# V turned token-major on VectorE in the RWKV scan, and a phase's semaphores cleared inside the next phase

### Which function is being tuned?

```python
def _rwkv7_scan(r, decay, k, v, kk, a, reverse):
    # S (B, H, N_v, N_k): S_t = S_{t-1} (diag(w_t) - kk_t^T (a_t * kk_t)) + v_t^T k_t ; y_t = S_t r_t
    def step(S, inp):
        r_t, w_t, k_t, v_t, kk_t, a_t = inp
        sa = jnp.einsum('bhij,bhj->bhi', S, -kk_t)
        S = (S * w_t[:, :, None, :] + sa[..., None] * (kk_t * a_t)[:, :, None, :]
             + v_t[..., None] * k_t[:, :, None, :])
        y = jnp.einsum('bhij,bhj->bhi', S, r_t)
        return S, y
    ...
y = (_rwkv7_scan(rH, dec_f, k2, vH, kk, aH, reverse=False)
     + _rwkv7_scan(rH, dec_b, k2, vH, kk, aH, reverse=True))
```

### What does the change do?

V is turned with b and k. VectorE gets a second transpose per lane and step, of V's 128x256 columns of the pack as they were loaded, and the block copies of GpSimd and ScalarE take three arrays instead of two. The identity matmuls, their PSUM use, the copy out and the waits on them are gone; `right_side` waits for the row copies. The tile `rows` grows by V, which had lain in the spare half of `main_acc`. Apart from this, the block that cleared a phase's semaphores is gone from every phase: `Memory` hands them to `Retired`, the next phase's SyncE stream clears them first thing, and they are given back for reuse when that phase ends. One clearing block is left at the very end.

```diff
+class Retired:
+    def __init__(self):
+        self.waiting, self.cleared = [], []
+    def clear(self, sp):
+        ids, runs = sorted(n for nums, _ in self.waiting for n in nums), []
...
+        for run in runs:
+            sp.sem_clear(run)
+        self.cleared += self.waiting
+        self.waiting = []
+    def release(self):
+        for _, held in self.cleared:
+            held.close()
+        self.cleared = []
 class Memory:
-    def clear_semaphores(self):
-        if self.sems:
...
-            with self.nc.Block() as block:
-                @block.sync
-                def _(sp):
-                    for run in runs:
-                        sp.sem_clear(run)
+    def retire(self):
+        self.retired.release()
+        self.retired.waiting.append((self.nums, self.held))
...
         @block.sync
         def _(sp):
+            retired.clear(sp)
...
-        bk_t = [spare[:, (2 * KT + 4 * d) * P:(2 * KT + 4 * d + 4) * P].rearrange("p (j q t) -> p j q t", j=2, q=4) for d in range(2)]
+        BKV = 12 * C
+        bkv_t = [spare[:, 2 * KT * P + d * BKV:2 * KT * P + (d + 1) * BKV].rearrange("p (j q t) -> p j q t", j=3, q=4) for d in range(2)]
-        rows = per_slot("rows", [P, 2, 4, C])
-        v_rows = [[spare[:, (3 * KT + 4 * d + 2 * u) * P:(3 * KT + 4 * d + 2 * u + 2) * P].rearrange("p (q t) -> p q t", q=4) for u in range(2)] for d in range(2)]
+        rows = per_slot("rows", [P, 3, 4, C])
+        v_rows = [[r[:, 2] for r in rows[d]] for d in range(2)]
...
# gpsimd
-                            nc.gpsimd.tensor_copy(rows[d][slot(m, d)][quadrant(s, x), :, :, part(x)], bk_t[d][quadrant(s, x), :, :, part(x)]).then_inc(rows_kept[d], 1)
+                            nc.gpsimd.tensor_copy(rows[d][slot(m, d)][quadrant(s, x), :, :, part(x)], bkv_t[d][quadrant(s, x), :, :, part(x)]).then_inc(rows_kept[d], 1)
...
# tensor
-            def turn_v(m):
...
-                    for q in QS:
-                        for s in HEADS:
-                            mm = pe.matmul(halves(YB)[rows_of(s), d, q], pack[d][slot(m, d)][rows_of(s), q, V_COL:V_COL + C], stack_ident[rows_of(s)],
-                                           start=True, stop=True)
-                    mm.then_inc(v_turned[d], 1)
...
             def right_side(m, d):
                 i = nth(m, d)
                 pe.wait_ge(kr_set[d], i + 1)
-                pe.wait_ge(v_set[d], i + 1)
+                pe.wait_ge(rows_set[d], 4 * (i + 1))
+                pe.wait_ge(rows_kept[d], 4 * (i + 1))
...
                 for d in lanes(m):
                     last_level(m, d)
-                turn_v(m + 1)
...
# scalar
-                    nc.scalar.copy(rows[d][slot(m, d)][quadrant(s, 1 - x), :, :, part(x)], bk_t[d][quadrant(s, x), :, :, part(1 - x)]).then_inc(rows_set[d], 1)
-            def v_out(m):
...
-                    nc.scalar.copy(v_rows[d][slot(m, d)], halves(YB)[:, d]).then_inc(v_set[d], 1)
+                    nc.scalar.copy(rows[d][slot(m, d)][quadrant(s, 1 - x), :, :, part(x)], bkv_t[d][quadrant(s, x), :, :, part(1 - x)]).then_inc(rows_set[d], 1)
...
# vector, turn(m), at the end of step m - 1
                 for d in lanes(m):
                     i = nth(m, d)
                     dve.wait_ge(made_bk[d], 2 * (i + 1))
+                    dve.wait_ge(loaded[slot(m, d)][d], 2 * loads(m, d))
...
-                    nc.vector.transpose(bk_t[d].rearrange("p j q t -> p (j q t)"), bk[d][:].rearrange("p j q t -> p (j q t)")).then_inc(turned[d], 1)
+                    nc.vector.transpose(bkv_t[d][:, 0:2].rearrange("p j q t -> p (j q t)"), bk[d][:].rearrange("p j q t -> p (j q t)")).then_inc(turned[d], 1)
+                    nc.vector.transpose(bkv_t[d][:, 2], pack[d][slot(m, d)][:, :, V_COL:V_COL + C]).then_inc(turned[d], 1)
```

More of the change, by code:

```diff
@@ L92, with __init__ @@
 LOG_EXP, SIGMOIDS, SILU = "natural_log_exp_and_others", "sigmoid_and_others", "silu_and_others"
-class Memory:
-    def __init__(self, nc, ctx, tag):
-        self.nc, self.ctx, self.tag, self.sems = nc, ctx, tag, []
-        ctx.callback(self.clear_semaphores)
-    def clear_semaphores(self):
-        if self.sems:
[L104 to L109, removed]
-            with self.nc.Block() as block:
-                @block.sync
-                def _(sp):
-                    for run in runs:
-                        sp.sem_clear(run)
+class Retired:
[3 more added lines that the diff above has]
+        ids, runs = sorted(n for nums, _ in self.waiting for n in nums), []
+        for i in ids:
+            if runs and runs[-1].stop == i:
+                runs[-1] = range(runs[-1].start, i + 1)
+            else:
+                runs.append(range(i, i + 1))
+        for run in runs:
[6 more added lines that the diff above has]
+        self.cleared = []
+class Memory:
+    def __init__(self, nc, ctx, tag, retired):
+        self.nc, self.ctx, self.tag, self.nums, self.held, self.retired = nc, ctx, tag, [], ExitStack(), retired
+        ctx.callback(self.retire)
+    def retire(self):
+        self.retired.release()
+        self.retired.waiting.append((self.nums, self.held))
     def sb(self, name, shape, dt=F32):
@@ L122, in sem @@
     def sem(self, name):
-        s = self.ctx.enter_context(self.nc.semaphore(f"{self.tag}_{name}"))
-        self.sems.append(s)
+        s = self.held.enter_context(self.nc.semaphore(f"{self.tag}_{name}"))
+        self.nums.append(s.num)
         return s
@@ L140, in under @@
     with ExitStack() as short:
-        exact = Memory(m.nc, short, m.tag + "_exact").sb(name, shape)
+        exact = Memory(m.nc, short, m.tag + "_exact", m.retired).sb(name, shape)
     return exact, m.sb(name, shape, F32R)
@@ L152, in nth_product, with ffn1_phase @@
     return N_PRODUCTS * f + (i if f else FIRST_ORDER.index(i)) + 1
-def ffn1_phase(nc, a, x_h, x_l, x_f, acc, vecs, place, mean_ones):
+def ffn1_phase(nc, retired, a, x_h, x_l, x_f, acc, vecs, place, mean_ones):
     with ExitStack() as ctx:
-        m = Memory(nc, ctx, "ffn")
+        m = Memory(nc, ctx, "ffn", retired)
         HALF_K, HALF_T, NP = KT // 2, T // 2, N_PRODUCTS
@@ L601, with norm_phase @@
 EXPANDED = {P_11: (0, 1), P_12: (2, 3, 4), P_6: (5, 6, 7), P_5: (8, 9, 10), P_7: (11, 12, 13), P_3: (14, 15), P_4: ()}
-def norm_phase(nc, tag, acc, ones, vecs, gain, bias, steps, width, scale=1.0, xh=None, xl=None,
+def norm_phase(nc, retired, tag, acc, ones, vecs, gain, bias, steps, width, scale=1.0, xh=None, xl=None,
                out=None, ends=None, resid=None, eps=LN_EPS, starts=None, fillers=(0, 0), ahead=None, values=None, load_tables=False, ps=None):
     with ExitStack() as ctx:
-        m = Memory(nc, ctx, tag)
+        m = Memory(nc, ctx, tag, retired)
         squares, rstd = m.sb("squares", [P, 2, KT, width]), m.sb("rstd", [P, 2, width])
@@ L846, in _ @@
                 nc.gpsimd.tensor_copy(resid[:, 0:HALF], acc[:, 0:HALF, OWN]).then_inc(resid_kept, 1)
-        if starts is not None:
-            @block.sync
-            def _(sp):
+        @block.sync
+        def _(sp):
+            retired.clear(sp)
+            if starts is not None:
                 starts(sp)
-        if out is not None:
-            @block.sync
-            def _(sp):
+            if out is not None:
                 out_d, stored = out
@@ L953, in add_bias, with linear_phase @@
         inst.then_inc(done, 1)
-def linear_phase(nc, tag, tiles, x, mode, dest, scale=1.0, starts=None, unbiased=None, ahead=SplitTiles.AHEAD, ps=None):
+def linear_phase(nc, retired, tag, tiles, x, mode, dest, scale=1.0, starts=None, unbiased=None, ahead=SplitTiles.AHEAD, ps=None):
     SLOTS, N = tiles.SLOTS, KT
     with ExitStack() as ctx:
-        m = Memory(nc, ctx, tag)
+        m = Memory(nc, ctx, tag, retired)
         ps = m.psum() if ps is None else ps
@@ L1020, in _, with rwkv_in_phase @@
                 add(n)
-def rwkv_in_phase(nc, a, xh, xl, acc, weights, gate_low, place, keep, vecs, kk_b, kk_b_stored, stored, pack_d, extra, gate, bonus, head_ones, g):
+def rwkv_in_phase(nc, retired, a, xh, xl, acc, weights, gate_low, place, keep, vecs, kk_b, kk_b_stored, stored, pack_d, extra, gate, bonus, head_ones, g):
     with ExitStack() as ctx:
-        m = Memory(nc, ctx, "rin")
+        m = Memory(nc, ctx, "rin", retired)
         SLOTS = 3
@@ L1478, in _, with gla_in_phase @@
             add_bonus(3)
-def gla_in_phase(nc, a, xh, xl, acc, weights, kk_b_stored, stored, gate_low, place, keep, v, q, k_out, q_in, k_in, q_st, decay, decay_back):
+def gla_in_phase(nc, retired, a, xh, xl, acc, weights, kk_b_stored, stored, gate_low, place, keep, v, q, k_out, q_in, k_in, q_st, decay, decay_back):
     with ExitStack() as ctx:
-        m = Memory(nc, ctx, "gin")
+        m = Memory(nc, ctx, "gin", retired)
         SLOTS = 3
@@ L1661, in _, with gla_scan_phase @@
                     tt(arr[:, u], arr[:, u], q[:, u].unsqueeze(1).broadcast_to([P, 2, W]), ALU.mult)
-def gla_scan_phase(nc, a, xh, v, k_out, q_in, k_in, q_st, decay, decay_back, place, out, mem):
```

(74 more changed lines are left out.)

26 lines of the change are left out of this document (6 added, 20 removed).

### Where does the old version spend its time?

One profiled execution on the slowest core, in us unless ns is written; L12 is line 12 of the kernel. 1 busy time (PEld: TensorE's weight loads), 2 busy tenths in 40 slices (PEclk: granted clock), 3 DMA queues, 4 the chain that ended last, 5 costly groups with the idle time before them and its releaser, 6 DMA issues. The chain is left out here.

```text
span 1615.2 us, 28653 instructions; the slowest of 8 cores (1590.5 to 1615.2 us)
## 1 busy us (share of the span) xinstructions
PE 1483.8 (92%) x11311; PEld 1247.0 (77%) x11311; DVE 1101.9 (68%) x1943; ACT 641.6 (40%) x1141; POOL 119.9 (7%) x246
## 2 busy tenths in 40 slices
PE   4999999999999999956999799879898899999996
PEld 3788888888888888825776678757788788889996
DVE  7877777877777777765887734536677654458873
ACT  5532332322322332273545423335554443445542
POOL 0000000000000000000000000523343102000000
PEclk9999999999999999967999999979999988779998
DMA  5121121111111111002144410043323062227750
GB/s 172 40 79 40 44 74 39 53 65 40 53 66 39 58 60 40 14 27 76 42 150 147 134 58 22 34 147 94 95 69 114 4 234 104 107 69 271 237 181 20
DMA packets 46119, 137.68 MB, mean 85 GB/s; under 512 B 3618, under 2 KB 24098, under 8 KB 39204
## 3 DMA queue, kind: packets, MB, share of 16 engines
q1 hardware_dynamic: 45988, 135.85, 25.5%
HBM read 124.53 MB, written 11.30 MB: 84 GB/s over the span
## 5 line engine op out<-in xcount | busy, mean ns | idle before, releaser
L451 DVE TENSOR_TENSOR main_acc<-main_acc,ffn_psum 128x512 f32<-128x512 f32 x352 | 228.7, 684 | 57.0 <-PE ffn_psum L249 57.0
L235 PE MATMUL ffn_psum<-x_x_h,ffn_w_h 128*128 128x512 f32 x616 | 242.0, 393 | 22.1 <-DVE x_x_l L455 19.1
L235 PE MATMUL ffn_psum<-x_x_l,ffn_w_h 128*128 128x512 f32 x616 | 240.7, 391 | 0.0
L235 PE MATMUL ffn_psum<-x_x_h,ffn_w_l 128*128 128x512 f32 x616 | 240.7, 391 | 0.0
L235 PEld LDWEIGHTS ffn_psum<-x_x_h,ffn_w_h 128*128 128x128 f32 x616 | 116.2, 189 | 50.0 <-DVE ffn_w_l L412 16.1
L249 PE MATMUL ffn_psum<-ffn_hid_h,ffn_wo_h 128*128 128x512 f32 x352 | 137.3, 390 | 1.4 <-DVE ffn_hid_l L494 1.1
L249 PE MATMUL ffn_psum<-ffn_hid_h,ffn_wo_l 128*128 128x512 f32 x352 | 137.0, 389 | 0.0
L249 PE MATMUL ffn_psum<-ffn_hid_l,ffn_wo_h 128*128 128x512 f32 x352 | 136.9, 389 | 0.0
L235 PEld LDWEIGHTS ffn_psum<-x_x_h,ffn_w_l 128*128 128x128 f32 x616 | 116.3, 189 | 24.4
L235 PEld LDWEIGHTS ffn_psum<-x_x_l,ffn_w_h 128*128 128x128 f32 x616 | 116.4, 189 | 23.8
L2934 PE MATMUL ffn_psum<-window_x,window_wi_h 128*128 128x384 f32 x352 | 104.7, 371 | 0.7 <-PEq L110 0.7
(11 more groups left out here) (439 smaller groups left out, 3207.9 us busy)
## 6 DMA issues: line engine op xcount, KB each, us to landing
ffn_raw_in<-ffn_w_in_dram SPq DMA_DIRECT2D x22, 1024.0 KB, 6.0
x_raw<-mix_w_in_dram SPq DMA_DIRECT2D x27, 512.0 KB, 3.7
main_acc<-ffn_w_in_dram SPq DMA_DIRECT2D x12, 1024.0 KB, 5.7
ffn_raw_out<-ffn_w_out_dram SPq DMA_DIRECT2D x22, 512.0 KB, 3.8
window_second<-ffn_w_in_dram SPq DMA_DIRECT2D x10, 1024.0 KB, 6.7
rws_pack<-pack SPq DMA_DIRECT2D x19, 386.0 KB, 4.9
pack<-rin_pack SPq DMA_DIRECT2D x4, 1544.0 KB, 7.9
window_second<-ca_w_kv_dram SPq DMA_DIRECT2D x12, 512.0 KB, 6.8
```

Of the source, the lines that this page charges most:

```text
L235: mm = pe.matmul(out, w[:, i, k * P:(k + 1) * P], x[:, i, k], start=(start and k == 0 and j == 0), stop=(k == HALF_K - 1 and j == 2), skip ...
L451: tt(acc[:, o, cols], acc[:, o, cols], ps[:, at:at + HALF_T], ALU.add).then_inc(added, 1)
```

### How long did it take before?

| what | value |
| --- | --- |
| median of 3 runs | 1612.46 us (1608.82 to 1616.96) |
| the profiled execution's own time | 1617.02 us |
| its span on the slowest core (core 3) | 1615.2 us |
| spans of the 8 cores | 1590.5 to 1615.2 us |
| mean granted TensorE clock, by core | 0.950 to 0.971 |
| PE / PEld busy | 1483.8 (92%) / 1247.0 us (77%) |
| DVE busy | 1101.9 us (68%) |
| ACT busy | 641.6 us (40%) |
| POOL busy | 119.9 us (7%) |

### What did the forecast say?

TensorE was taken to be what the others wait for ahead of every RWKV scan step. 4 us from the scan and 6 us from the semaphores, together 10 us of 1612.46, gave 1602 us, range 1593 to 1610.

### Did it help?

New time over old: 0.9879, so faster.

The kernel after runs at 0.9879 of the time before (95% interval 0.9849 to 0.991): 1612.46 us times 0.9879 is 1593.0, 19.5 us less (14.5 to 24.3). Forecast were 10 us less, 1602 us, in a range of 1593 to 1610: the time lies on the lower edge of that range, and the gain is nearly twice the forecast.

The account below looks back on a forecast made before the run.

Parts of the forecast that it names:

- TensorE is waited for at the turn of a scan step, and 0.6 us are won there: RWKV scan, turn between steps: the others wait for TensorE; without its V matmuls the scores could begin 0.6 us earlier.
- the 5 us forecast: RWKV scan: 0.6 us at each of some nine turns, 5 us, less where ScalarE's inverse is late.
- VectorE's added transposes fit into its gap: Turn of a scan step: V transposes of 445 ns, 0.9 us per step, just fit VectorE's gap, shortened from 1.74 to 1.1 us.
- the strongest way in which this could have failed: RWKV scan: VectorE carries the steps; 8.5 us of transposes and longer GpSimd copies eat the gain, 1613 us or slightly above.
- 1 us given back through ScalarE's longer row copies, so 4 us from the scan: RWKV scan: ScalarE's row copies add 0.6 us per step against V copies removed; 1 us taken back, 4 us gained.
- 6 us from the phase ends: Gaps between phases: one of two exchanges between all engines goes, 0.3 to 0.43 us, about 17 times, 6 us.

### Why was the prediction right in direction and gave half the size?

**The main cause.** The kernel took 0.9879 of the time before (0.9849 to 0.991), 19.5 us less. About 14 us of that are work taken off the path, and the runs show what it was: the matmuls that turned V on TensorE between two steps of the RWKV scan (4.7 us of the scan in the mean of three traces with them and three without, 6.2 us in the one pair before and after), and a meeting of all engines at each phase end (6.6 us), with 1.7 us of TensorE's clock that hung on one of these meetings. On a core with the same mean clock in both traces the terms sum to 14.4 us, and its span fell by 14.2 (1599.3 to 1585.1 us). With either half alone the kernel took 0.9922 of the time before (intervals 0.9878 to 0.9966 for V, 0.9876 to 0.9968 for the semaphores). Of the cores whose mean clock was 0.965 or more, V alone took off 5.2 us, the semaphores alone 9.8 and 10.3, both together 14 to 15.5. The rest of the 19.5 us is not shown to come from the change.

**TensorE is waited for at the turn of a scan step, and 0.6 us are won there: right.** With the kernel changed, the time from the last copy of a step to the first mask of the next fell from 2.95 to 2.39 us in the middle steps, over the nine turns between the ten steps from 30.7 to 25.6 us, the 5 us forecast. With the matmuls put back, unread, beside all the rest of the change it was 30.4 us. What ends the wait at the turn now is ScalarE's copy of the inverse, for which TensorE sits idle 0.31 us.

**VectorE's added transposes fit into its gap: right.** They take 0.402 us, forecast 0.445, two per step. With them left out, nine turns take 25.64 us, as with them. So the strongest way in which this could have failed, VectorE carrying the steps, is ruled out at the turn.

**1 us given back through ScalarE's longer row copies, so 4 us from the scan: in agreement, but too small to be resolved.** Each copy grew from 402 to 509 ns, 0.11 us and not the estimated 0.15 to 0.2. Against 76 of them 19 copies of V at 374 ns went, so ScalarE has only 1.0 us more work in the whole scan, 0.1 us per step, where the estimate comes to 0.45 to 0.85 us per step net of the V copies. Eight whole steps, clock drops left aside, took 168.1, 167.6 and 166.1 us in three traces with V on TensorE and 162.1, 163.9 and 164.7 in three with V on VectorE: 3.7 us less in the mean, where the eight turns in them fell by 4.8. So about 1 us came back inside the steps, but traces of one and the same scan lie over 2 us apart, and no run put it down to ScalarE. The pair before and after alone shows 6.0 us; that is one draw out of this scatter and no sign of a further gain.

**6 us from the phase ends: right, in size and mechanism.** Half of each of the two gaps that were read, 0.3 to 0.43 us, was to go about 17 times. Fourteen gaps fell from 9.85 to 4.05 us, 0.41 us each, to 0.27 to 0.35 us; with the gap between the two input phases (0.62 to 0.40 us) and the tail of the program (4.24 to 3.66 us) 6.6 us in all.

**The clock was not in the sum: the term that was missed.** The prediction took TensorE's speed as given. Before, 6 of 8 cores had 3.41 us at 0.50 of full speed, beginning 0.1 to 1.2 us after their first matmul of the finish phase, behind 1.97 us in which TensorE had idled; on core 0 the phase's granted clock was 0.91 and it took 19.65 us. After, TensorE idles 1.39 us there, and in 6 of 8 cores the clock stays at 1.00 and the phase takes 17.95 us. With a clearing block put back at this one place the idle time was 2.05 us, and 7 of 8 cores had the drop and 19 us or more again. Over all kernels profiled, 38 of 40 cores kept the clock behind 1.39 us, and 19 of 24 lost it behind 1.97 or 2.05 us. This is 1.7 us, a sixth of what the prediction had in all. The runs show the idle time and the drop together, 1.97 or 2.05 us ahead of 3.41 us at 0.50, and that the block put back brings both; they do not show what lowers the clock, nor how long an idle time it takes.

**What stays open.** The terms sum to 14.4 us and the ratio says 19.5, with an interval that begins at 14.5. Before, four of the eight cores (2, 3, 6 and 7) ran the projections and the attention behind the scan at a low granted clock (0.78 or 0.79 from 1312 to 1440 us), and two more (4 and 5) had such a stretch from 934 us on (0.80 up to 1057 us); after, none of the eight had one (0.97 to 1.00 from 1312 to 1440 us). Core 3 and core 0 of the kernel before, from the first projection to the last norm ahead of the second feed-forward net:

```profile
1311.20:1440.60 129.40, 119.44 (x700) 109.10 (x700) 65.23 (x117) 48.13 (x86) 9.34 (x8) 0.79 0.25 92
```

```profile
1316.96:1429.21 112.25, 100.77 (x700) 92.62 (x700) 64.95 (x117) 47.64 (x86) 9.93 (x8) 0.98 0.27 105
```

The same 700 matmuls, 17 us apart. A run is as slow as its slowest core, so fewer such stretches shorten the median. But the change does not make them rarer: in 22 timed executions of the kernel after, 86 of 176 cores had a mean clock below 0.965, and in only 2 were all eight above, the profiled one among them; of the kernel before it was 81 of 272, in 34 executions. Traces of kernels with most of the change have such stretches too, always on two neighbouring cores: with the V matmuls put back (cores 4 and 5, 0.81 and 0.80 from 936 to 1080 us), with one clearing block put back (0 and 1, 0.79 and 0.81 from 1328 to 1480 us). So the clean trace of the kernel after was luck. Beyond 14 to 15.5 us the gain hangs on how many cores of the compared executions were so disturbed: none of the 22 executions of the kernel before in that comparison took under 1608.8 us, while the 10 of the 34 later ones in which all eight cores had a mean clock of 0.965 or more took 1598.1 to 1604.8. That this accounts for the rest of the 19.5 us is likely and not shown. In these stretches the traces have 0.81 (core 3 of the kernel before, 1300 to 1400 us), and short drops to 0.50 (there 3.41 us from 1401.80 and 6.83 us from 1425.69) make a mean of 0.79. The kernel before had this behind the scan on two of the cores 0 to 3 (2 and 3) and on two of 4 to 7 (6 and 7). From 1312 to 1440 us cores 0 and 1 stood at 0.99 in the mean, with one drop to 0.50 of 3.41 us each, and cores 4 and 5 at 0.97, with two such drops each; the rest of that time all four were at 1.00. What lowers the clock there no run shows.

### What carries over to other kernels?

Work that only rearranged data and sat on TensorE between two dependent steps cost time at each step here, though it was only 11.4 of TensorE's 1483.8 us of busy time (the 304 matmuls of V, core 3 before): 0.6 of the 0.9 us between the last level and the scores came back, until ScalarE's copy was what TensorE waited for. So look for an engine that idles in the same window, here VectorE with 1.74 us, and check that what is added fits in. A block between phases cost a meeting of all engines here, 0.41 us, with one to four instructions of one engine in it, so put such work into the stream of an idle engine in the next phase. And price an idle stretch of TensorE by the clock behind it as well: here 0.66 us more of idling (1.39 to 2.05 us) went with 1.7 us more for the same 76 matmuls.

### What did the runs show that had not been expected?

- Behind 1.39 us of idling TensorE kept its full clock in 38 of 40 cores; behind 1.97 to 2.05 us it fell to 0.50 of full speed, for 3.41 us in 18 cores and 6.83 in one, in 19 of 24. Without a drop the short phase took 17.95 us, with one of 3.41 us 19.65.
- A copy of 32 partitions grew from 256 to 384 elements by 0.11 us on ScalarE (402 to 509 ns) and by 0.11 us on GpSimd (393 to 500 ns).
- VectorE's transpose of 128x256 took 402 ns out of the strided pack, and 445 ns out of `n_sb`, which the instruction just before it on VectorE had written. Which of the two differences makes the 43 ns was not tested.
